# A convolution module's second half: eight idle products, another order of broadcasts, LayerNorm and squares dealt out anew between VectorE and GpSimd

## The edit

- A new job `spin` on PE, ahead of the broadcasts: eight matmuls of 128x128 by 512 (bf16) into bank 0, whose result nobody reads.
- The broadcasts in the order mean for VectorE, deviation for VectorE, mean for the copy, deviation for the copy.
- All eight chunks of tile 1's LayerNorm on VectorE, in order 0 to 7. POOL's first chunk of tile 2 waits until VectorE is through with tile 1.
- The squares of the odd chunks of tiles 1 and 2 on POOL in place of ACT.
- The sum of the last square of tile 0 is delayed by five ticks in place of two; as `late` lets only its first entry go, the sums of tile 1 behind it are delayed too. Loop 2 calls `tick(2)`.

```diff
-    def norm_chunk(ctx, c, t, source, lag=3, over=None):
+    def norm_chunk(ctx, c, t, source, lag=3, over=None, engine="act"):
...
-        p.add("act", "squares", "sq", (l, k, c, t), s, source, over)
+        p.add(engine, "squares" if engine == "act" else "pool_squares", "sq", (l, k, c, t), s, source, over)
...
-        for which in range(2):
-            for copy in range(2):
+        p.add("pe", "products", "spin", (i,), p.freed[0])
+        for copy in range(2):
+            for which in range(2):
                 b = LNB[which][copy]
                 p.add("pe", "products", "lnb", (i, which, copy), b, p.freed[b])
+        for which in range(2):
             p.add("sp", f"ln_save{which}", "ln_save", (i, which), by=16)
             p.add("sp", f"ln_spread{which}", "ln_spread", (i, which), by=16)
...
-            return "pool" if ch in ((5, 7), (3, 5, 7), (1, 3, 5, 7))[t] else "dve"
+            return "pool" if ch in ((5, 7), (), (1, 3, 5, 7))[t] else "dve"
...
-        for ch in (0, 1, 3, 2, 4, 5, 6, 7):
+        for ch in range(8):
             ln_whole(1, ch, engine_of(1, ch))
...
-                norm_chunk(ctx, fch, t, p.freed[b], 2)
+                norm_chunk(ctx, fch, t, p.freed[b], 5 if (t, fch) == (0, 7) else 2, None,
+                           "pool" if t and fch % 2 else "act")
...
             product(k, 2)
             gates(1)
-            p.tick(1)
+            p.tick(2)
...
+            elif kind == "spin":
+                if job[2]:
+                    w.wait_ge(*job[2])
+                for _ in range(8):
+                    ins = e.matmul(ps[0], lhsT=ones_b[:, :], rhs=hT[:, 0, 0:512], start=True, stop=True)
                 ins.then_inc(sems["products"], 1)
...
+            elif kind == "sq":
+                l, k, c, t = key
+                s, source, _ = job[2:]
+                w.wait_ge(*source)
+                if ("sq_slot", s - 6) in slot:
+                    w.wait_ge(*at[slot["sq_slot", s - 6]])
+                e.tensor_tensor(out=sq[s % 6][:, :], in0=xs(c, t), in1=xs(c, t),
+                                op=ALU.mult).then_inc(sems["pool_squares"], 1)
             elif kind == "lnsub":
                 i, t, ch = key
                 m = job[2]
+                if t == 2:
+                    w.wait_ge(*at["lnmul", i, 1, 7])
```

More of the change, by code:

```diff
@@ L1163, in tensor_program @@
                                        start=(ch == 0), stop=False, skip_group_check=True)
+                ins.then_inc(sems["products"], 1)
+            elif kind == "spin":
[3 more added lines that the diff above has]
+                    ins = e.matmul(ps[0], lhsT=ones_b[:, :], rhs=hT[:, 0, 0:512], start=True, stop=True)
                 ins.then_inc(sems["products"], 1)
```

## The computation

```python
def conv_module(h, w_pw1, w_dw, b_dw, ln_g, ln_b, w_pw2):
    a, g = jnp.split(h @ w_pw1, 2, axis=-1)
    u = a * jax.nn.sigmoid(g)
    u = depthwise_conv(u, w_dw, width=31) + b_dw
    u = jax.nn.silu(layer_norm(u, ln_g, ln_b))
    return u @ w_pw2
...
xp = xp + g1c * yp                                     # residual
hp = modulate(rms_norm(xp, norm_g[l, 1]), sh2c, sc2c)  # norm
xp = xp + g2c * sq_relu_mlp(hp, w_up[l], w_down[l])
```

## The kernel as it stood

| | |
|---|---|
| median of 3 runs | 2459.48 us (2456.74 to 2461.28) |
| profiled execution, its own time | 2459.26 us |
| its span on the slowest core (core 5) | 2457.7 us |
| spans of the eight cores | 2443.3 to 2457.7 us |
| mean granted TensorE clock of the cores | 0.983 to 0.985 |
| layer 1, core 5: first `lnb` to first MLP product of tile 2 | 863.28 to 944.74 us |
| layer 3, core 5: the same | 2041.15 to 2122.38 us |

### Its profile

How to read it: one execution, slowest core, us unless ns; L and a number is a source line. 1 busy time by engine, 2 the same in 40 slices (tenths; PEclk the granted TensorE clock), 3 DMA queues, 4 the chain that set the end, 5 groups by cost and what they waited for, 6 DMA issues and landing times.

```text
span 2457.7 us, 41660 instructions; the slowest of 8 cores (2443.3 to 2457.7 us)
## 1 busy us (share of the span) xinstructions
PE 2319.0 (94%) x14828; PEld 1094.9 (45%) x14828; DVE 1469.0 (60%) x2008; ACT 1323.7 (54%) x2106; POOL 278.8 (11%) x411
## 2 busy tenths in 40 slices
PE   2799989999999989999999998999999998999998
PEld 1344544444444534444444544444444454444443
DVE  1466766778446587769345776687853667532324
ACT  2455777657353577648244677674744446620324
POOL 2111101000001141100002110000000114000000
PEclk9899999999999989999999999999999998999999
DMA  9745716756323306596233442366641530232222
GB/s 185 167 107 126 142 36 113 129 105 110 61 44 73 65 18 107 97 147 121 48 65 110 109 103 44 69 110 105 108 71 19 98 65 18 52 52 52 52 52 103
DMA packets 74210, 212.44 MB, mean 86 GB/s; under 512 B 7436, under 2 KB 13708, under 8 KB 73880
## 3 DMA queue, kind: packets, MB, share of 16 engines
q0 software_dynamic: 49168, 169.30, 39.8%
q1 hardware_dynamic: 24840, 40.46, 4.9%
HBM read 332.73 MB, written 31.48 MB: 148 GB/s over the span
## 4 chain that ended last, share of the span: by engine, by line
PE 84%; DMA 5%; DVE 4%; ACT 3%; issue 3%; SPq 0%; POOL 0%; DVEq 0%; ACTq 0%; POOLq 0%
PE ps L1015 60%; PE ps L1064 12%; DMA ring<-wall 3%; PE ps L1146 3%; PE ps L1097 2%; PE ps L1125 2%; PE ps L1038 2%; PE ps L1128 2%; DVE scr L1455 2%; DMA xTs<-xT 1%; ACT hTs L1261 1%; DVE xTs L1425 1%; DMA scr<-big 1%; DVE big L1535 1%; PE ps L1182 0%
## 5 line engine op out<-in xcount | busy, mean ns | idle before, releaser
L1015 PE MATMUL ps<-hTs,ring 128*128 128x512 bf16 x4160 | 910.3, 379 | 13.4 <-ACT hTs L1261 7.6
L1015 PE MATMUL ps<-big,ring 128*128 128x512 bf16 x3072 | 678.7, 379 | 0.0
L1015 PEld LDWEIGHTS ps<-hTs,ring 128*128 128x128 bf16 x4160 | 406.4, 98 | 506.4 <-issue 21.8
L1015 PEld LDWEIGHTS ps<-big,ring 128*128 128x128 bf16 x3072 | 300.4, 98 | 361.3 <-issue 0.2
L1425 DVE SCALAR_TENSOR_TENSOR xTs<-ps,mod,xTs 128x512 f32<-128x512 f32 x288 | 213.7, 749 | 374.7 <-PE ps L1015 348.4
L1431 DVE TENSOR_TENSOR big<-big 128x512 bf16<-128x512 f32 x384 | 261.8, 690 | 173.0 <-ACT big L1270 168.0
L1270 ACT ACTIVATE big<-ps 128x512 f32<-128x512 f32 x384 | 224.1, 590 | 251.1 <-PE ps L1015 213.2
L1225 ACT ACTIVATE scr<-xTs 128x512 bf16<-128x512 f32 x200 | 121.6, 623 | 287.6 <-DVE xTs L1425 247.7
L1455 DVE SCALAR_TENSOR_TENSOR scr<-ps,vecs_s,scr 128x512 f32<-128x512 f32 (+1 forms) x320 | 194.8, 664 | 36.3 <-PE ps L1097 35.4
L1064 PE MATMUL ps<-hTs,ring 128*128 128x512 bf16 x768 | 193.8, 393 | 15.6 <-ACT hTs L1261 8.4
L1280 ACT ACTIVATE scr<-scr 128x1024 bf16<-128x1024 f32 (+1 forms) x160 | 147.2, 920 | 105.9 <-DVE scr L1455 105.9
(11 more groups left out here) (94 smaller groups left out, 1898.5 us busy)
## 6 DMA issues: line engine op xcount, KB each, us to landing
ring<-wall POOLq DMA_DIRECT2D x104, 1024.0 KB, 10.4
big<-wada POOLq DMA_DIRECT2D x72, 512.0 KB, 6.8
kTo<-big SPq DMA_DIRECT2D x48, 256.0 KB, 2.6
vo<-big SPq DMA_DIRECT2D x48, 256.0 KB, 2.1
scr<-tabs POOLq DMA_DIRECT2D x16, 736.0 KB, 8.6
yT<-scr SPq DMA_DIRECT2D x24, 256.0 KB, 2.1
xTs<-xT POOLq DMA_DIRECT2D x2, 2048.0 KB, 30.5
scr<-big SPq DMA_DIRECT2D x64, 54.0 KB, 7.3
```

The lines of the kernel that those rows point to most:

```text
L1015: ins = e.matmul(ps[b], lhsT=wv[:, kc, fc * fw:(fc + 1) * fw], rhs=src[:, kc, t * 512:(t + 1) * 512], start=(kc == 0), stop=(kc == nk - 1))
```

## Measured

Change in run time: -0.43%.

The changed kernel takes 2447.98 us (median), the kernel before 2459.77 us beside it. Their ratio is 0.9957, 95% interval 0.9941 to 0.9973, so 10.6 us less (6.6 to 14.5). The forecast was 6.0 less. The profiled execution took 2451.09 us by its own time, and its span on the slowest core (core 2) is 2449.5.

What follows compares the result with a forecast made beforehand. TensorE, busy 94% of the span, was taken as the bound, so only its waits and slow clock count. Gains of 1.2 + 1.8 = 3.0 us a layer, twice 6.0, gave 2453.4 us, range 2443.5 to 2463.

Steps and rivals of the forecast that it cites:

- E: The moment VectorE leaves tile 1's LayerNorm, 888.14 before; forecast at 886.9, 1.2 us sooner in each layer.
- Idle products, clock: Ahead of the broadcasts on PE: idle products cost 0.3 to 2.0 us and may buy broadcasts in 3.6 us.
- the middle of three cases: At the broadcasts: full clock holds only until they begin (chance 0.35), tile 1's LayerNorm on VectorE ending 1.2 us sooner.
- Order of broadcasts: Deviation second, copy's mean third: VectorE's fourth chunk gains nothing at half clock, 2.1 us at full clock.
- Tile 1 on VectorE: Tile 1's LayerNorm: eight chunks alone on VectorE take 11.2 us, where five beside POOL took 13.3.
- Loop 1: Up to `product(0, 2)`: its last Silu at E + 23.4 against 23.1, table loads replaced by POOL's squares; gives nothing.
- Loop 2 and the MLP: After `product(0, 2)`: stalls of 2.42 and 1.40 go, MLP tile 2 at E + 54.8 against 56.6; 1.8 us less.
- POOL's queue: Next two weight loads behind POOL's last square, at E + 44.2 instead of 38.7; hidden, priced at nothing.
- Rival 1: Clock holds through the broadcasts in both layers: 5.9 us less in each layer, 2447.7 us; chance 0.17.
- Rival 2: Clock falls during the idle products and POOL's squares take 1.71: 0.5 us in each layer, 2458.5 us; chance 0.22.
- Rival 3: In loop 2 ACT's and VectorE's times run one after the other: 3.2 us slower in each layer, 2465.7; chance 0.13.

Runs made afterwards that it cites:

- experiment 1: The eight idle products alone added to the kernel before, broadcasts in the old order; 2454.61 us, ratio 0.9987 to the kernel before.
- experiment 11: The new pace alone (sum of tile 0's last square after five ticks, `tick(2)` in loop 2) on the kernel before; 2447.41 us, ratio 0.9950 to it.
- experiment 3: The changed kernel with the broadcasts back in the old order (mean, mean copy, deviation, deviation copy); 2445.69 us, ratio 0.9946 to the kernel before.
- experiment 4: The changed kernel with each `ln_copy` behind the Silu it stood ahead of on ACT; 2448.05 us, ratio 0.9960 to the kernel before.

## Looking back

### Why the prediction was right, and where it missed

The sign, the two places of the gain (a sooner E, a shorter way from E to the MLP) and the time within its range were right. By the marks the gain was 5.9 us in each layer and not 3.0, and one step, the order of the broadcasts, cost time.

- **Idle products, clock: mis-sized.** The forecast went by the middle of three cases, a clock that holds only until the broadcasts begin, in which the idle products cost 0.3 us and give nothing. The clock held longer everywhere: for 2.6 to 5.9 us of broadcasts, on core 2 in layer 1 through about four of the eight halves (two in 1.12 us and six in 4.33, at some 0.45 each at full clock and 0.895 at half), and in four places through all of them. B fell from 6.85 to 5.01. The delay was 0.4 us where 0.3 was forecast. Net of it the idle products are worth 1.7 us in each layer by two experiments.
- **Order of broadcasts: wrong.** It was to give nothing at half clock and 2.1 us at full. The 2.1 compares with the old order at half clock, so it holds the gain of the clock as well: experiment 1, with the old order, has VectorE's fourth chunk 1.5 us sooner than before (7.02 us after the statistics group on the mean, 8.49 before) and the changed kernel 1.4 (7.13). The order alone costs 0.67. The step saw that the copy stands ahead of the first Silu. It missed that VectorE is busy with its three subtractions when the deviation arrives, so that there was nothing to win, and that the later copy of the mean starts POOL 0.8 us later, into VectorE's tile 1.
- **Tile 1 on VectorE: right in kind.** A chunk takes 1.40 us (882.60 to 883.99 in the rows after), and alone the edit gives 1.22. On core 2 the eight took 11.9 us (876.6 to 888.54), against 11.2 and 0.5 of collision. All three together moved E by 2.47 us on the shown cores, and by 2.60 on the mean, where 1.2 was forecast.
- **Loop 1: right in kind.** The forecast was a wait of 3.1 us inside `product(0, 2)` that ends at E + 23.4; it was 2.62 and ended at E + 22.5. The square took 1.04 us where I took 1.3; three of them are 0.8 of the 0.9. But "gives nothing" was a sum of two large terms that cancel. The table loads go because the sum of tile 0 is late, not because of the squares: experiment 11 has no such wait at all. POOL's squares of tile 1 then bring it back. I had named both halves, and didn't see that they could be had apart.
- **Loop 2 and the MLP: right, mis-sized by 0.5.** Waits of 0.71, 0.71 and under 0.3 stood where 0.9, 0.9 and 0.8 were forecast. The steps behind them went every 1.94 us, as said. No stall stood ahead of the MLP's tile 1. Its tile 2, 48 matmuls of 0.216 us behind 931.53, starts at 941.9, E + 53.4, against E + 54.8: 0.9 of the difference is loop 1's, 0.5 loop 2's.
- **POOL's queue: right.** The weight loads were issued at 931.11, E + 42.6 (forecast E + 44.2), and nothing waited for them.
- **Rival 1** had nearly the time (2447.7), and in part by luck. Its mechanism, a clock that holds through the broadcasts, occurred in four of the 16 places, and even there E came 23.0 to 23.3 us after the last statistics group where the rival has 22.45 (884.0 - 861.55); its 4.1 us in E were 2.60 on the mean, and the distance behind E made up for it. That PE was busy did not bring the clock back: it was busy for 2.00 of 2.00 us between 870 and 872, at 0.50, and in the kernel before for all 7.16 us of the broadcasts at 0.895 a half. The rule that "activity releases the throttle" (the Trainium skill, page "TensorE: Matmul & The Clock Gate", part 1) does not agree with these broadcasts.
- **Rival 2** (nothing gained) fell with both its halves: the clock held through the idle products, and the squares took 1.04, not 1.71. **Rival 3** (loop 2 serialised) fell with the steps of 1.94 us.

One thing stays open: what sets the moment at which the clock falls. With eight idle products it fell 2.6 to 5.9 us after the start of the first broadcast in the changed kernel, 2.8 to 6.1 in experiment 1 and 2.7 to 6.1 in experiment 3, in each run differently from place to place. The order shows no part in that. The broadcasts merely last 4.22 us at full clock in the new order, with its pause of 0.29, and 3.69 in the old, so that the clock outlasts them in fewer places.

### What to carry to other kernels

When a step "gives nothing" because a removed cost and an added one cancel, price them as two changes: here the late sum was worth 2.3 us in each layer beside `tick(2)` (the whole new pace 5.5), and the squares gave 2.2 of it back. Work moved to a free engine costs nothing only where that engine's own queue has no work that another waits for behind it: by the marks four squares cost 2.8 us among POOL's LayerNorm chunks, and four others gained 0.6 behind them. Before an input is brought forward for an engine, look at what that engine is doing when it arrives, and at which engine gets its own input later. And look at more than the slowest core: its trace was the one in which the clock fell earliest, and read alone it gives the wrong cause for the order's price.

### What the runs showed of the hardware

- The fp32 broadcasts, 32 rows deep, keep PE busy all the time and still let the granted clock fall to 1.2 GHz. In the kernel before it fell between 0.8 us ahead of the first broadcast and 2.6 us behind its start. With six or eight wide bf16 products behind the narrow statistics work and ahead of the broadcasts it stayed at 2.4 GHz until 2.6 to 6.1 us behind that start: all eight halves in 3.69 us on core 1 in experiment 1, against 7.16.
- A square on POOL with the same fp32 operand twice and a bf16 output takes 1.04 us for 128x512, and its multiplications of two fp32 operands into fp32 take 1.27.
- VectorE's four residuals that read PSUM took 2.72 us, 0.68 each, with POOL at work beside them; where both inputs of a VectorE step lay in SBUF beside POOL, it took 1.18 on core 7 (experiment 3), 1.50 in experiment 4 and 1.75 before. That agrees with the Trainium skill, page "SBUF — State Buffer", section "Who interferes with whom": a VectorE instruction with two SBUF inputs contends with a GpSimd instruction that reads SBUF, as the second input comes through the read interface that the two engines share, and one with at most one SBUF input does not.
